# A relative-bias scratch of 16 shifted copies instead of 128, its read-back in eight parts, and x loaded from two queues

### What is the reference?

```python
for i in range(DEPTH):
    h = h + 0.5 * rms_norm(swiglu_ffn(rms_norm(h, ...), ffn1_w_gu[i], ffn1_w_down[i]), ...)
    proj = rms_norm(h, mix_norm_pre[i]) @ w_in[i]      # 1024 x 6916
    # four mixers on proj: A forgetting attention, B short conv, C conformer conv,
    # D sliding-window attention, window 128, 8 heads, with
    #     s = s + band_bias;  band_bias = rel_bias[t5_causal_bucket(dist)]
    # gates, sum, w_o, norm, residual
    h = h + 0.5 * rms_norm(swiglu_ffn(rms_norm(h, ...), ffn2_w_gu[i], ffn2_w_down[i]), ...)
    h = h + sigmoid(rms_norm(h, ...) @ w_ple_gate[i]) * rms_norm(p[i] @ w_ple[i], ...)
```

### What was edited?

The scratch holds 16 copies per head instead of 128 (8 x 16 x 512 floats, 256 KB). As a group of 16 partitions needs only 16 different shifts relative to its first, the band is read back in eight loads of 16 partitions (128 KB each, 128 runs of 1 KB), with the group's offset in the address. These loads and the wait for the scratch leave extra1(1) and go to the first four pairs of the input projection, two loads behind each pair. The wait on the semaphore band now counts eight loads.

At the start SP issues only the first half of x. ScalarE's queue loads the bias table, waits for the first half of x and then loads the second. VectorE waits for the first half only and clears its part of zt. GpSimd clears the other part after its copies and after the second half has landed, and only then issues the scratch write.

```diff
+BAND_COPIES = 16
-        relscr = nc.dram_tensor("rel_scratch", (DH, 128, 512), F32, kind="Internal").ap()
+        relscr = nc.dram_tensor("rel_scratch", (DH, BAND_COPIES, 512), F32, kind="Internal").ap()
@@ SyncE
-            for t in range(TOK):
-                sp.dma_start(h[:, t, :], A["x"][0, t * 128:(t + 1) * 128, :]).then_inc(sem("x_in"), 16)
-            with nc.allow_non_contiguous_dma(reason="32 x 8 table, once"):
-                sp.dma_start(relT[:, :], A["rel_bias"].rearrange("b h -> h b")).then_inc(sem("rel_in"), 16)
+            sp.dma_start(h[:, 0, :], A["x"][0, 0:128, :]).then_inc(sem("x_in0"), 16)
...
+                def band_rows(b):
+                    q0 = BAND_COPIES * b
+                    src = bass.AP(relscr.tensor, 127 - q0, [[511, BAND_COPIES], [BAND_COPIES * 512, DH], [1, SEQ]])
+                    sp.dma_start(bandD[q0:q0 + BAND_COPIES, :, :], src).then_inc(sem("band"), 16)
...
-                    sp.wait_ge(sem("relscr"), 16)
-                    sp.dma_start(bandD[:, :, :], bass.AP(relscr.tensor, 127, [[511, 128], [128 * 512, DH], [1, SEQ]]))\
-                      .then_inc(sem("band"), 16)
...
                     cols(U_HEAD + 2 * c + 1, A["w_in"], 512, 512 * c, n)
+                    if c == 0:
+                        sp.wait_ge(sem("relscr"), 16)
+                    if c < 4:
+                        for b in range(2 * c, 2 * c + 2):
+                            band_rows(b)
@@ ScalarE, ahead of its loop
+            with nc.allow_non_contiguous_dma(reason="32 x 8 table, once"):
+                act.dma_start(relT[:, :], A["rel_bias"].rearrange("b h -> h b")).then_inc(sem("rel_in"), 16)
+            act.wait_ge(sem("x_in0"), 16)
+            act.dma_start(h[:, 1, :], A["x"][0, 128:256, :]).then_inc(sem("x_in1"), 16)
@@ VectorE
-            dve.wait_ge(sem("x_in"), 16 * TOK)
-            for t in range(TOK):
-                dve.memset(zt[:, t], 0.0).then_inc(sem(f"h3_{t}"), 1)
+            dve.wait_ge(sem("x_in0"), 16)
+            dve.memset(zt[:, 0], 0.0).then_inc(sem("h3_0"), 1)
...
-                        dve.wait_ge(sem("band"), L16)
+                        dve.wait_ge(sem("band"), dve.snap(L * 128) + 128)
@@ GpSimd
+            pool.wait_ge(sem("x_in1"), 16)
+            pool.memset(zt[:, 1], 0.0).then_inc(sem("h3_1"), 1)
             pool.wait_ge(sem("relrow"), 1)
-            pool.dma_start(relscr[:, :, :], relrow.unsqueeze(1).to_broadcast([DH, 128, 512])).then_inc(sem("relscr"), 16)
+            pool.dma_start(relscr[:, :, :], relrow.unsqueeze(1).to_broadcast([DH, BAND_COPIES, 512]))\
+                .then_inc(sem("relscr"), 16)
```

### What did one profiled run look like?

The page is one execution under the profiler, slowest core; times in us unless marked ns, Lnnn a source line. Parts: engine busy times, 40 slices in busy tenths (PEclk is TensorE's granted clock), DMA queues, the critical chain, the costliest instruction groups (busy, mean ns, idle before and its releaser), DMA issues.

```text
span 1392.9 us, 17344 instructions
## 1 busy us (share of the span) xinstructions
PE 1293.5 (93%) x5972; PEld 1057.9 (76%) x5972; DVE 823.9 (59%) x767; ACT 657.4 (47%) x706; POOL 254.2 (18%) x210
## 2 busy tenths in 40 slices
PE   5299999899999989999969999989999998999996
PEld 4178887788778778888758888878887776888874
DVE  4154555455898765445656554564479886554464
ACT  3144444655645454444455444455664535444444
POOL 3030001310033460000433000040102256100015
PEclk9699999999999999999989999999999999999999
DMA  7675554635545446555257555555554544655641
GB/s 198 149 238 193 182 181 157 220 122 190 173 161 188 151 169 202 183 193 196 91 196 245 192 192 181 181 174 180 177 168 141 190 156 158 207 181 187 201 155 46
DMA packets 156842, 245.29 MB, mean 176 GB/s; under 512 B 9250, under 2 KB 108648, under 8 KB 156776
## 3 DMA queue, kind: packets, MB, share of 16 engines
q1 hardware_dynamic: 152280, 239.22, 51.4%
q0 software_dynamic: 1040, 2.10, 1.4%
q10 hardware_dynamic: 3456, 3.15, 0.8%
HBM read 241.29 MB, written 3.15 MB: 175 GB/s over the span
## 4 chain that ended last, share of the span: by engine, by line
PE 58%; issue 23%; POOL 6%; DVE 5%; DMA 4%; ACT 3%; SPq 0%; POOLq 0%; ACTq 0%; DVEq 0%
PE ps L1239 55%; DMA rel_scratch<-bandD 3%; PE ps L1286 3%; DVE hg L786 2%; POOL h L1139 1%; ACT whi L461 1%; DVE wlo L751 1%; POOL st L1134 1%; DVE hg L780 1%; POOL S L1139 1%; POOL st L1136 1%; DMA raw<-in_ffn_w_gu 1%; POOL hg L1139 1%; ACT gates L470 1%; ACT hg L470 0%
## 5 line engine op out<-in xcount | busy, mean ns | idle before, releaser
L751 DVE TENSOR_TENSOR wlo<-raw,whi 128x2048 fp32r<-128x2048 f32 (+1 forms) x216 | 507.5, 2352 | 348.4 <-ACT whi L461 181.4
L1239 PE MATMUL ps<-whi,xhi 128*128 128x512 f32 (+1 forms) x1280 | 502.9, 401 | 50.0 <-DVE S L795 32.9
L1239 PE MATMUL ps<-wlo,xhi 128*128 128x512 f32 (+1 forms) x1280 | 490.6, 391 | 0.0
L1239 PE MATMUL ps<-whi,xlo 128*128 128x512 f32 (+1 forms) x1280 | 490.4, 391 | 0.0
L1239 PEld LDWEIGHTS ps<-whi,xhi 128*128 128x128 f32 x1280 | 243.1, 191 | 106.6 <-DVE S L795 35.0
L461 ACT ACTIVATE whi<-raw 128x2048 fp32r<-128x2048 f32 (+1 forms) x120 | 225.7, 1884 | 146.6 <-PE ps L1239 98.2
L1239 PEld LDWEIGHTS ps<-whi,xlo 128*128 128x128 f32 x1280 | 243.8, 190 | 51.5
L1239 PEld LDWEIGHTS ps<-wlo,xhi 128*128 128x128 f32 x1280 | 244.4, 191 | 47.7
L467 ACT ACTIVATE whi<-raw 128x2048 fp32r<-128x2048 f32 x96 | 183.5, 1911 | 100.9 <-PE ps L1239 100.9
L1134 POOL TENSOR_TENSOR st<-st,epsc 128x1 f32<-128x1 f32 x36 | 28.3, 787 | 735.6 <-ACT hg L470 665.5
L1239 PE MATMUL ps<-whi,yhi 128*128 128x512 f32 x448 | 142.5, 393 | 1.2 <-DVE ylo L755 0.8
(11 more groups left out here) (127 smaller groups left out, 822.6 us busy)
## 6 DMA issues: line engine op xcount, KB each, us to landing
raw<-in_ffn_w_gu SPq DMA_DIRECT2D x176, 512.0 KB, 4.7
raw<-in_w_in SPq DMA_DIRECT2D x104, 512.0 KB, 4.4
raw<-in_ffn_w_down SPq DMA_DIRECT2D x88, 512.0 KB, 3.9
raw<-in_w_o SPq DMA_DIRECT2D x16, 512.0 KB, 3.6
raw<-in_w_ple_gate SPq DMA_DIRECT2D x16, 512.0 KB, 3.6
raw<-in_w_br_d SPq DMA_DIRECT2D x8, 512.0 KB, 3.6
gbias<-in_b_gate ACTq DMA_DIRECT2D x24, 128.0 KB, 3.1
raw<-in_w_in SPq DMA_DIRECT2D x8, 260.0 KB, 2.9
```

Source lines behind the costliest of these rows:

```text
L751: dve.tensor_tensor(d, a, b, ALU.subtract).then_inc(sem("lo_ready"), 1)
L1239: return nc.tensor.matmul(out_, lhsT, rhs, start=start, stop=stop, skip_group_check=True)
```

### How fast was the old version?

| what | us |
|---|---|
| median of 3 runs | 1393.84 (1391.57 to 1394.92) |
| span of the profiled execution, first to last instruction | 1392.9 |
| the profiled execution's own time | the page gives only the span |

### Did it help?

The kernel now needs 2.3% less time.

The changed kernel takes 1361.82 us (median of 4 runs, 1358.91 to 1363.8) against 1394.05 us (4 runs) in the same measurement: ratio 0.9774, 95% interval 0.9757 to 0.9792, or 32 us less. The forecast was 1363.1 us. The profiled execution spans 1362.1 us and took 1363.8; it is the slowest of the four.

What follows compares the result with a forecast made beforehand. TensorE's pace was taken as the bound, except where the 2 MB scratch write starved weights in layer 0. 1392.9 - 31.5 + 0.8 - 0.5 + 0.5 = 1362.2 us of span, plus 0.9: forecast 1363.1 us, 8-in-10 range 1360 to 1369.

Steps and rivals of the forecast that it cites:

- the gap: Layer 0: TensorE's 26.19 us idle before the matmul at 62.95 and its aftermath vanish with the shorter write, 31.5 us less.
- the start: Before the first matmul: SP's earlier weight issues give -0.5 us; the write possibly catching unit 0's last packets gives +0.5.
- The 0.9 that was added for the median: Whole kernel: the median of the runs, 1393.84 us, was taken as 0.9 above the span.
- the mark: Row of 30 matmuls near the end of FFN 1; distance from the first matmul forecast at 172 us.
- The write's time: Scratch write in layer 0: shrunk by eight, it takes at least 5.7 us and at most 8.
- Rival (b): Scratch write: its time does not go with the copies; at half the time, 1371 us; chance 0.04.
- The band's loads: Input projection, both layers: eight narrow loads cost 0.4 us per layer, +0.8 in all; moving them from FFN 1 gives nothing.
- Rival (c): Input projection: narrow band loads choke the weights behind them, 97 us lost, 1460 us; chance 0.03.
- Rival (a): Start: the short write still catches the first weight unit, first matmul up to 5.7 us later, 1368 us; chance 0.10.

Runs made afterwards that it cites:

- e1: Kernel before with only the band's read-back moved, as eight loads, from FFN 1 into the projection, keeping 128 copies: 1393.87 us, ratio to before 1.0005.
- e2: Kernel before with only the write shrunk to 16 copies; the eight loads stay in FFN 1, start as before: 1361.37 us, ratio 0.9776.
- e8: Changed kernel with 64 copies, a write of 1 MB and two loads of 64 partitions: 1375.41 us.
- e9: Changed kernel measured again, unaltered, in one measurement with e10 and on the same chip: 1365.71 us, ratio 0.9799.
- e10: Kernel of e2 measured again beside the changed kernel: 1362.31 us, ratio 0.9771.
- e3: Changed kernel with its start undone, SP again loading both halves of x and the bias table first: 1362.58 us.
- e12: Changed kernel with 8 copies, a write of 128 KB and sixteen loads of 8 partitions: 1364.0 us.
- e4: Kernel before with only the new start, keeping 128 copies and the old read-back: 1392.53 us, ratio 1.0005.
- e11: Changed kernel with six one-element activations added behind ScalarE's two DMA issues, ahead of its loop: 1366.54 us.
- e6: Kernel of e3 with a wait and two tiny activations added ahead of ScalarE's loop: 1365.81 us.
- e5: Changed kernel with the bias table and second half of x loaded from GpSimd's queue instead of ScalarE's: 1363.6 us.

### Why was the prediction right?

**The number.** The forecast of the profiled span was 1362.2 us, and it is 1362.1. That it fits so closely is luck: the first profile has 1.1 us more from the gap than forecast, 1.75 more from the start and 1.3 more elsewhere (where +0.8 was allowed for the projection), and loses 4.0 in layer 1, for which there was no term. The 0.9 that was added for the median is also not what it seemed: it sets one execution against a median, and in every run the time is 1.7 to 1.9 over that execution's own span. What was right for its reason is the gap, by far the largest term.

**The gap (31.5 us less).** Right, and for the reason given. e1 and e2 tell the two causes apart: the wait moved without the shrinking gives 0, the shrinking alone all of it; with 64 copies (e8) a part of it is left. The distance from the first matmul to the mark was foreseen at 172; it is 171.09 in the first profile, 172.68 in e9, 172.06 and 171.87 in e2 and e10, and 173.38 at most (e3) over all ten profiles with 16 or 8 copies. Layer 1 of the kernel before was a good ruler for layer 0, to about 1 us: its own distance is 171.1 to 173.4 over all fourteen profiles.

**The write's time (5.7 to 8).** 7.5. The sizes 128 KB, 256 KB, 1 MB and 2 MB land in 5.9, 7.5, 24.1 and 46.0 us: 2 us and 22 us for each MB from 256 KB on. Rival (b), that it does not go with the copies, falls. The rate, 1.05 million bytes in 22 us, is 48 GB/s. The Trainium skill (SBUF — State Buffer, "Door 1: The DMA port swizzle") puts partitions 0 to 7 on two ports of about 27 GB/s, 54 together, an estimate from that page; the trace is about a tenth below it. As every write here leaves from the same 8 partitions, no run shows that it is the ports that set the rate.

**The band's loads (+0.8).** Rival (c) falls: TensorE waits for none of them in the projection, they land after 5.7 us in the median, close to the 6 that the prediction allowed, and making them narrower (e12 against e9) costs nothing. Moving them (e3 against e2, which differ in nothing else) gives 1.2 us more, less than runs differ. That they are free is not shown, though. From the mark to the first of the rows of 72 matmuls in FFN 2, the twenty layers with the read-back in the projection take 286.1 to 287.6 us, 287.0 in the mean. Of the eight with it in FFN 1 (before, e2, e4 and e10), three take 287.4 to 287.5, but five 284.5 to 285.2; the mean is 285.9. Over both layers that is some 2 us against the move. It is a tie that fourteen profiles show, and not a cause. Part of it is the granted clock: the end of this stretch in e10, in layer 0 (287.5 us in all) and in layer 1 (285.0), where the clock of the parts before is alike (columns as in the earlier trace rows; the clock is the third value from the end):

```profile
404.04:479.04 75.00, 68.15 (x297) 53.80 (x296) 52.38 (x44) 36.20 (x36) 40.78 (x26) 0.95 0.46 156
1079.35:1154.35 75.00, 68.52 (x306) 54.21 (x305) 51.93 (x44) 36.38 (x36) 41.24 (x25) 0.98 0.49 161
```

What sets the clock so, and whether the place of the loads has to do with it, stays open.

**The start (0 in sum, -0.5 and +0.5).** The sum is not refuted, the first profile misled. In it the first matmul came 1.75 us earlier. Over twelve profiles, unit 0 is split at 10.31, 12.60, 12.60, 12.04, 12.78 and 12.42 with the new start (changed kernel, e4, e8, e9, e11, e12), mean 12.1, and at 12.06, 11.62, 12.24, 11.56, 11.71 and 12.21 with the old (before, e1, e2, e3, e6, e10), mean 11.9. Without the 10.31, which no other profile comes near, the new start is at 12.5 in the mean, 0.6 later than the old. So the new start gains nothing, as the prediction argued from the same bytes going through the same engines, and may lose some tenths. Rival (a), the write catching unit 0, is not seen at its price of 5.7: with the new start the split is never later than 12.8, and where it is at 13.04 (e5), the write is issued only at 14.96, behind it. Whether the write costs unit 0 some tenths, as it is issued at about 11.8 to 12.2 with the new start, stays open.

**What was missing: the turn between the layers.** ScalarE's idle before its first table load in layer 1 is 5.00, 4.93, 4.70, 5.11, 4.50, 4.33 and 4.34 in the seven profiles with its two DMA issues ahead of the loop and 4.88 with padding, and 3.06, 3.15, 1.93, 4.67, 2.79 and 3.35 in the six without. The means are 4.7 and 3.2. TensorE's wait behind it is 3.3 in the mean of the first group and 2.2 in that of the second. So about 1 us in the mean, and up to 2, of the change's gain are lost in layer 1. e10, with nothing ahead of the loop and 4.67, shows that this is a tendency and not a rule, and e11 that it does not grow with the number of instructions. What makes it stays open; no run here looked at how ScalarE's instructions are fetched.

The medians of one kernel differ by up to 4 us from one measurement to the next (1361.8 and 1365.7 for the changed one), so nothing can be said here of differences under 2 us between measurements.

No other version is shown to be faster over all its measurements, but all of the change's gain is in its first part, the shorter write. The version of e2 and e10, which only shrinks the write, has 0.9776 and 0.9771, against 0.9774 and 0.9799 of the changed kernel. Where both ran side by side, it was 3.4 us faster, and the turn and the stretch above are two places where the other two parts may cost 1 to 2 us each. It is also the simpler one.

### What carries over to other kernels?

When an engine waits long for a load, see when that load was issued. If it was issued in time, look for another transfer that fills half of the DMA engines at a low rate, and make that one smaller rather than later to be waited for. A repeated stage without the disturbance is the best ruler for what its removal is worth, and a gain of under 2 us at the start needs more than one profile. When a change has several parts, run the one that carries the forecast alone: here the other two brought nothing that can be seen.

### What was not expected of the hardware?

While the 2 MB write ran, a DMA issue could hold SP's queue for long: 12.67 us for a load of 3 KB in e1, beside 0.3 us for the same load behind the write in the kernel before. The weights kept little of the DMA engines beside the write: unit 3, 1 MB issued at 16.46, was split at 58.26, only when a 2 MB write that moved 46 GB/s was through; from 40 to 45 us only 62 GB/s were moved in all. And the turn of ScalarE's loop took between 1.93 and 4.67 us for the same program in two profiles, taken on two chips.
